# Weaving projections and modulation matmuls between the heads of two attentions

### What is the reference?

```python
u = rmsnorm(h, g_pre_mix)                       # 256 x 1024
proj = u @ w_in                                 # qa 512, ka 128, va 128, qb 512, kb 512, vb 512
o_a = rmsnorm(windowed_gqa_sink(qa, ka, va, rel_bias_table, sink_a), g_out_a)   # 8 heads
o_b = rmsnorm(dilated_mixture(qb, kb, vb, rel_bias_table), g_out_b)             # 8 heads
mix = concatenate([o_a, o_b]) @ w_o
h = h + rmsnorm(mix, g_post_mix)
v_ = rmsnorm(h, g_pre_mlp)                      # then w_up, relu squared, w_down, ...
# later, for layer 0 and layer 1
shift, scale, gate = split(silu(c) @ w_mod + b_mod)    # for c and for c_ctx
u_next = rmsnorm(h, norm) * (1 + scale) + shift
```

### What does the change do?

The projections of the second attention (qb, kb, vb) are issued between the slots of the first attention, twelve pieces over 20 slots, with the PSUM banks 3 and 7 for them; the first attention's value products then have bank 6 alone instead of 6 and 7. Four modulation steps are issued between the slots of the second attention; the two after it are gone, and of the four after w_o two are left. The chunks of these four modulation steps are loaded ahead of those of w_o.

```diff
--- before.py
+++ after.py
@@ -1,3 +1,4 @@
+import functools
 import math
 from contextlib import ExitStack
 
@@ -101,7 +102,7 @@
 class Banks:
 
 
-    RINGS = {"gemm": (0, 1, 2, 7), "mod": (3, 6), "turn": (4, 5), "values": (6, 7), "up": (4, 5, 6, 7), "scores": (0, 1, 2),
+    RINGS = {"gemm": (0, 1, 2, 7), "mod": (3, 6), "mod1": (3,), "turn": (4, 5), "values": (6, 7), "values1": (6,), "side": (3, 7), "up": (4, 5, 6, 7), "scores": (0, 1, 2),
              "down0": (0,), "down1": (1,), "down2": (2,), "down3": (3,), "decay": (0, 1), "ml": (2, 3, 4, 5), "heads": (6, 7),
              "level": (0, 1, 2, 3, 6, 7)}
 
@@ -345,13 +346,13 @@
     chunk_fm("qb", "w_in", 768, 1280)
     chunk_fm("kb", "w_in", 1280, 1792)
     chunk_tm("vb", "w_in", 1792, 2304)
+    chunk_mods(4)
     chunk_tm("wo0", "w_o", 0, 512)
-    chunk_mods(2)
     chunk_tm("wo1", "w_o", 512, 1024)
     for c in range(8):
         chunk_fm(f"up{c}", "w_up", c * 512, c * 512 + 512)
         if c == 0:
-            chunk_mods(4)
+            chunk_mods(2)
         if c:
             for h in range(2):
                 chunk(f"down{c - 1}.{h}", ("w_down", 4 * c - 4, 4 * c, h * 512, h * 512 + 512))
@@ -424,6 +425,8 @@
     fm("qb", "x", all4, 0, S, ac_out)
     fm("kb", "x", all4, 0, S, dv_out)
     tm("vb", "x", [0, 1], dv_out)
+    for name in ("qb.0", "qb.1", "kb.0", "kb.1", "vb"):
+        PROJ[name]["ring"] = "side"
     tm("wo0", "o", [0, 1], ac_out)
     tm("wo1", "o", [0, 1], dv_out)
     tm("pg0", "h", [0, 1], dv_out)
@@ -591,12 +594,30 @@
                 do("gemm", name, kc, it)
             chunk_done(c, name, kc, it)
 
-    def attend(key, during={}):
+    def attend(key, during={}, side=()):
+
         flush_rows()
-        for n in range(len(att_items(key)) + 4):
+        slots, side, done = len(att_items(key)) + 4, list(side), 0
+        for n in range(slots):
             do("att", key, n)
             for step in during.get(n, ()):
                 do(*step)
+            while done < len(side) * (n + 1) // slots:
+                side[done]()
+                done += 1
+
+    def gemm_steps(*names):
+
+        def one(name, kc, it, last):
+            def go():
+                do("gemm", name, kc, it)
+                if last:
+                    chunk_done(PROJ[name]["chunks"][kc], name, kc, it)
+            return go
+        return [one(name, kc, it, it == PROJ[name]["items"][-1]) for name in names for kc in range(len(PROJ[name]["chunks"])) for it in PROJ[name]["items"]]
+
+    def mod_steps(n):
+        return [functools.partial(mods, 1) for _ in range(n)]
 
     mod_at = [0]
 
@@ -614,16 +635,15 @@
     do("turn", "x")
     halve_on()
     do("tables")
-    for name in ("qa.0", "qa.1", "kva", "qb.0", "qb.1", "kb.0", "kb.1", "vb"):
+    for name in ("qa.0", "qa.1", "kva"):
         project(name)
-    attend("a")
-    attend("b", {5: [("rstd", "oa")], 9: [("turn", "oa")]})
-    mods(2)
+    attend("a", side=gemm_steps("qb.0", "qb.1", "kb.0", "kb.1", "vb"))
+    attend("b", {5: [("rstd", "oa")], 9: [("turn", "oa")]}, side=mod_steps(4))
     do("rstd", "ob")
     do("turn", "ob")
     project("wo0")
     project("wo1")
-    mods(4)
+    mods(2)
     do("resid", "mix")
     do("rstd", "v")
     do("turn", "v")
@@ -778,7 +798,7 @@
         def gemm(name, kc, it):
             p = PROJ[name]
             if kc == 0:
-                ps = bank("gemm", ("P", name, it), (p["evac"], "P", name, it))
+                ps = bank(p.get("ring", "gemm"), ("P", name, it), (p["evac"], "P", name, it))
                 last = TILES[FILLS[p["src"]][-1]] - 1
                 filled(p["src"], it if p["kind"] == "tm" else last)
             ps = psum.at("P", name, it)
@@ -808,6 +828,9 @@
                 keys = c["keys"][qt]
                 ps = bank("scores", ("S", key, n), (ac_exp, key, n))
                 if key == "a":
+                    pe.wait_ge(dv_out, "P", "kva", 2)
+                    pe.wait_ge(ac_out, "P", "qa.1", 3)
+                elif key == "b":
                     pe.wait_ge(dv_out, "P", "vb", 1)
                     pe.wait_ge(ac_out, "P", "qb.1", 3)
                 elif key == "m":
@@ -828,7 +851,7 @@
             if n >= 4:
                 qt, h = items[n - 4]
                 if h % 4 == 0:
-                    bank("values", ("O", key, qt, h // 4), (dv_heads, key, qt, h // 4))
+                    bank("values1" if key == "a" else "values", ("O", key, qt, h // 4), (dv_heads, key, qt, h // 4))
                 po = psum.at("O", key, qt, h // 4)
                 pe.wait_ge(ac_pT if (h + qt) % 2 else dv_pT, key, n - 4)
                 products(pe_values, (key, n - 4), [(po[:, (h % 4) * P:(h % 4 + 1) * P], probsT[:, (n - 4) % 4, j * P:(j + 1) * P], c["v"](h, j))
@@ -837,7 +860,7 @@
         def mod(at):
             k0 = 4 * (at % 2)
             if k0 == 0:
-                bank("mod", ("M", at // 2), (dv_modrow, at // 2))
+                bank("mod1" if at < 4 else "mod", ("M", at // 2), (dv_modrow, at // 2))
                 pe.wait_ge(ac_misc, "csilu")
             ps, name = psum.at("M", at // 2), ("mod", at)
             pe.wait_ge(landed[number[name] % LAND], name)
```

### What did one profiled run look like?

One profiled execution on the slowest core, in us unless ns is written; L12 is line 12 of the kernel. 1 busy time (PEld: TensorE's weight loads), 2 busy tenths in 40 slices (PEclk: granted clock), 3 DMA queues, 4 the chain that ended last, 5 costly groups with the idle time before them and its releaser, 6 DMA issues.

```text
span 1307.9 us, 13381 instructions
## 1 busy us (share of the span) xinstructions
PE 1129.5 (86%) x5466; PEld 857.3 (66%) x5466; DVE 568.6 (43%) x854; ACT 437.0 (33%) x695; POOL 187.3 (14%) x207
## 2 busy tenths in 40 slices
PE   4889998999997979868999976997969858898987
PEld 4866557888884617535787644882847548886765
DVE  3754443444445433124546545342343215444543
ACT  4243433434443423234522222231143241122332
POOL 2500112000001230220000000030240006300001
PEclk8985999999998897899998977998978865698988
DMA  8740154555453581222013300135131300033020
GB/s 295 243 161 1 63 172 142 182 179 182 161 193 122 178 278 33 69 64 97 1 33 97 118 12 1 42 104 177 53 95 39 122 1 1 30 132 97 2 96 33
DMA packets 82625, 134.00 MB, mean 102 GB/s; under 512 B 3761, under 2 KB 41475, under 8 KB 82308
## 3 DMA queue, kind: packets, MB, share of 16 engines
q1 hardware_dynamic: 79520, 120.54, 28.1%
q0 software_dynamic: 2032, 8.08, 1.9%
q10 hardware_dynamic: 1012, 4.53, 1.0%
HBM read 132.04 MB, written 1.10 MB: 102 GB/s over the span
## 4 chain that ended last, share of the span: by engine, by line
PE 69%; issue 10%; DVE 8%; ACT 7%; POOL 3%; DMA 3%; POOLq 0%; DVEq 0%; ACTq 0%
PE banks L801 31%; PE banks L750 17%; PE banks L873 7%; PE banks L846 5%; PE banks L858 4%; DVE w_lo L1067 3%; ACT w_hi L1515 3%; PE banks L826 3%; DMA wraw<-in_l_w_mod 2%; PE banks L765 1%; ACT probs L1524 1%; ACT uT_hi L1586 1%; PE banks L908 1%; POOL arena L1929 1%; DVE presplit L1093 1%
## 5 line engine op out<-in xcount | busy, mean ns | idle before, releaser
L1067 DVE TENSOR_TENSOR w_lo<-wraw,w_hi 128x2048 fp32r<-128x2048 f32 (+3 forms) x89 | 213.2, 2397 | 261.3 <-ACT w_hi L1515 261.2
L1515 ACT CAST w_hi<-wraw 128x2048 fp32r<-128x2048 f32 (+3 forms) x89 | 166.3, 1870 | 288.5 <-PE banks L801 239.1
L801 PE MATMUL banks<-w_hi,uT_hi 128*128 128x512 f32 (+3 forms) x480 | 186.1, 388 | 3.2 <-DVE uT_lo L1072 2.2
L801 PE MATMUL banks<-w_lo,uT_hi 128*128 128x512 f32 (+3 forms) x480 | 184.5, 384 | 0.0
L801 PE MATMUL banks<-w_hi,uT_lo 128*128 128x512 f32 (+3 forms) x480 | 184.3, 384 | 0.0
L750 PE MATMUL banks<-arena 64*128 64x128 f32 (+8 forms) x552 | 160.6, 487 | 22.8 <-DVE arena L1440 6.1
L750 PEld LDWEIGHTS banks<-arena 64*128 64x128 f32 (+3 forms) x552 | 96.3, 273 | 52.5 <-issue 19.8
L801 PEld LDWEIGHTS banks<-w_hi,uT_hi 128*128 128x128 f32 x480 | 93.2, 194 | 22.2 <-issue 2.1
L801 PEld LDWEIGHTS banks<-w_lo,uT_hi 128*128 128x128 f32 x480 | 93.0, 194 | 16.1
L801 PEld LDWEIGHTS banks<-w_hi,uT_lo 128*128 128x128 f32 x480 | 92.7, 193 | 16.5
L801 PE MATMUL banks<-uT_hi,w_hi 128*128 128x256 f32 (+1 forms) x272 | 92.8, 341 | 10.7 <-DVE w_lo L1067 10.7
(11 more groups left out here) (229 smaller groups left out, 1605.9 us busy)
## 6 DMA issues: line engine op xcount, KB each, us to landing
wraw<-in_l_w_in SPq DMA_DIRECT2D x26, 1024.0 KB, 5.2
wraw<-in_l_w_mod SPq DMA_DIRECT2D x24, 1024.0 KB, 5.2
wraw<-in_w_up SPq DMA_DIRECT2D x16, 1024.0 KB, 5.4
wraw<-in_w_down SPq DMA_DIRECT2D x16, 1024.0 KB, 5.0
wraw<-in_w_in SPq DMA_DIRECT2D x9, 1024.0 KB, 11.3
wraw<-in_l_w_out SPq DMA_DIRECT2D x8, 1024.0 KB, 5.1
wraw<-in_w_o SPq DMA_DIRECT2D x4, 1024.0 KB, 5.1
wraw<-in_w_ple_gate SPq DMA_DIRECT2D x4, 1024.0 KB, 5.4
```

The lines of the kernel that those rows point to most:

```text
L801: m = t.matmul(ps[:, 0:p["nt"]], l, r, start=(K + j == 0), stop=(kc == len(p["chunks"]) - 1 and k == kn - 1 and j == 2))
L1067: v.tensor_tensor(lo, raw(name), hi.bitcast(F32), ALU.subtract).then_inc(*dv_rest.tick(name))
L1515: a.copy(halves(name)[0], raw(name)).then_inc(*ac_round.tick(name))
```

### How fast was the old version?

| what | value |
| --- | --- |
| time before, median of 3 runs | 1309.41 us (1307.49 to 1310.54) |
| the profiled execution: its time, its span | 1309.25 us, 1307.9 us |
| its mean granted clock | 0.887 |
| TensorE matmul busy | 1129.5 us (86%) |
| TensorE weight load busy | 857.3 us (66%) |
| VectorE busy | 568.6 us (43%) |
| ScalarE busy | 437.0 us (33%) |
| GpSimd busy | 187.3 us (14%) |
| chain that ended last | PE 69%, issue 10%, DVE 8%, ACT 7% |

### Did it help?

Run time went up by 1.8%.

The kernel after takes 1334.33 us (median; 1331.78 to 1335.65) where the kernel before, measured once more beside it, takes 1309.97 us: 1.0183 times as long, with a 95% interval of 1.0167 to 1.0198. The profiled execution took 1331.78 us.

What follows compares the result with a forecast made beforehand. TensorE was taken to set the time, limited by its clock and by in-order ScalarE and VectorE. 1309 - 11 (first attention) + 18 (stops 15, steps 7, less 4) + 7 (clock) = 1323 us, range 1304 to 1340.

Steps and rivals of the forecast that it cites:

- The two stops: Second attention: ScalarE stands for w_o's late loads, casts and subtractions before the next softmax; two stops cost about 15 us.
- the clock that falls with them: Second attention: stops this long drop the clock, half of the remaining items at half speed; 7 us added.
- The first attention's gain: First attention with projections woven in: net minus 11 us, from a held clock and closed gap less the value bank's wait.
- the clock and the closed gap: First attention: 16 us gained from the clock holding and some 2 from the gap before it.
- the single bank for the value products: First attention: one value bank instead of two makes every fourth item wait for VectorE; about 7 us back.
- The modulation steps' price: Second attention: four modulation steps at 3.5 us, two of them from the 10 us tail, add about 7 us.
- the shorter tail and the later stretch: After the second attention: the shorter tail and later gap return about 4 us.
- The strongest way to the other side: Second attention: loads land early enough for stops under 3 us each and the clock holds, near 1298 us; faster 0.17.

### Why was the forecast right in kind and too small?

**The main cause.** The kernel became 24 us slower, and 18 to 19 of these came about because w_o's first two chunks were put behind the modulation chunks in the three landing slots, while their casts stay queued on ScalarE between the second attention's softmaxes. ScalarE waited 7.12 and 10.52 us for these loads, and TensorE for ScalarE. With w_o's first two chunks ahead of the modulation chunks again and all else as in the change, the kernel took 1315.72 us instead of 1334.33. With the loads as late as in the change but the casts queued after the attention, it took 1315.38. So it is the wait in the middle of an in-order queue that costs, and not the late load. The modulation steps are woven in both of these kernels, which stay 5 to 6 us slower than the kernel before.

**The two stops.** The forecast gave about 15 us for TensorE's two stops in the second attention and 7 for the clock that falls with them, 22 together. TensorE stood 7.2 and 8.3 us, with a granted clock of 0.62 in the 15 us between the stops; taking both away by either edit returned 18 to 19 us. This step held, as did the mechanism.

**The first attention's gain.** The forecast was 11 us: 18 gained from the clock and the closed gap, 7 lost to the single bank for the value products. The second attention began 8.1 us earlier, at 119.95 instead of 128.06. The clock over the first, with the projections among its heads, was 0.95; without them it had been 0.54. Both parts were too large, and that their difference came near is in part luck. TensorE waited 3.8 us for the value bank and not 7 (3.5 of them at once, after which its clock was 0.72 for 5 us). A second value bank, tried in a kernel with qb and kb woven into the first attention and vb into the second, changed nothing (1313.97 against 1313.49 us). By these numbers the gain without the bank's wait would have been about 12 us, an estimate, and not 18. Its cause was half wrong as well: the forecast put the clock's fall before the change down to the gap in which both engines split w_o's chunk. With these splits moved to the second attention's end and nothing woven, the first attention still ran at 0.57 over 40 us, and the kernel took 1306.92 us. With vb's four pieces in its first four slots besides, it ran at 1.00 and the kernel took 1292.91 us; with them in slots 1, 6, 11 and 16 it ran at 1.00 too, and the kernel took 1297.54. Dense work among the attention's heads kept the clock; the splits' absence alone did not.

**The modulation steps' price.** This is the term that was mis-sized. The forecast had four steps at 3.5 us, less two from the old tail behind the second attention, 7 more; of these it took 4 back for the shorter tail and the later stretch, about 3 net. The 7 are borne out: a woven step took TensorE 3.6 us at full clock. With both stops removed by the chunks' order, the second attention's stretch was still 10.4 us longer than before (44.3 against 33.9 us), which is two steps more and, by the rest, some 3 us for its start, where the clock was 0.50 for 6 us. The 4 us that should have come back did not: the stretch from w_o to the MLP took 45.1 us before with four steps in it, 45.9 in the change with two, and 44.8 with four again in the kernel with two woven. There a chain of squares, means and sums over ScalarE, GpSimd and VectorE sets the end; in the change it runs from 207.7 to 229.9 us. Steps that had filled idle time at no cost were moved to where TensorE was the limit.

**Putting it together.** Forecast: -11, +18, +7, in sum +14 us. Measured by stage: -8.1 up to the second attention, +30.2 from there to w_o, +0.8 after it, in sum 22.9. Of the 9 us between them, 3 are in the first attention and nearly 5 are the 4 us that did not come back and the 0.8 behind w_o; the stops, the steps and the clock came to about 30 where the forecast had 29. The strongest way to the other side, loads that land early enough for stops under 3 us each, did not come about: TensorE's longest wait on the stalled softmax was 8.3 us.

**Half the change alone.** The projections woven alone do not give a faster kernel: 1321.07 us. The first attention kept its clock, and the second, at 1.00 before, ran at 0.51 for 40 us. That swap was not foreseen: even the good half of the change pays only when the clock survives in both attentions.

The Trainium skill, on its page "TensorE: Matmul & The Clock Gate", section "HAM oscillation — how this bites in real kernels", describes waits for transfers after which the engine starts again throttled. This trace agrees, with ScalarE between the transfer and TensorE: after the first stop, 7.2 us without a matmul, TensorE came back at 0.50.

### What carries over to other kernels?

Before weaving work between the steps of a pipeline, follow what its bookkeeping queues on the other engines: here a cast that waited for a load stopped every later softmax on its engine, and that cost more than the idle time that was to be filled. Move filler only from where it holds something up: beside a chain on other engines it was free here, and between the second attention's heads it had its full price. A small amount of dense work over the first attention's start (four pieces, 1292.91 us, against 1306.92 without them among the heads) gave more than twelve pieces woven into it (1310.84 us with w_o's splits as late).

### What did the runs show that was not expected?

An attention of 16 items has two lasting speeds in these traces. At a clock of 0.50 TensorE was busy for 30.00 of 30 us (modulation steps alone woven) and the clock did not rise; at 1.00 the other attention, with the same kinds of matmuls, was busy for 21.90 of 24 us before the change and the clock did not fall. The speed that an attention has a few us after its start mostly stays: 0.57 over 40 us, 0.51 over 40 us, 1.00 over 31 us in three kernels.

A woven modulation step ended the low speed where the attention's own matmuls had not. In the change the steps that began at 157.49 and 176.51 us started at a clock of 0.50, and it was 1.00 from 162 and from 179 us on; they took 5.48 and 4.51 us, where the two steps ahead of the stops took 3.6 each. Windows of the kernel after, behind the first stop and around that step:

```profile
150.00:155.00 5.00, 4.22 (x15) 3.13 (x15) 2.41 (x11) 2.58 (x10) 0.00 (x0) 0.50 0.00 0
155.00:160.00 5.00, 5.00 (x11) 1.96 (x12) 1.02 (x3) 0.83 (x3) 0.60 (x1) 0.50 0.01 1
160.00:165.00 5.00, 5.00 (x20) 2.09 (x18) 0.00 (x0) 0.00 (x0) 0.00 (x0) 0.87 0.08 26
```

The speed is not quite settled by the program: the kernel with the projections woven and late splits took between 1300.43 and 1316.53 us, and in its profiled execution the clock fell 13 us into the second attention, at a point where no piece is woven and no split queued. What makes it fall there in some executions and not in others stays open.
